# Weighing values one attention unit later in layer 0, and another order of work around the end of layer 1's attention, in a two-layer hybrid encoder on eight cores

## What was changed

Layer 0: TensorE weighs the values of unit n-1 in unit n, behind its transposes. Odd units have their own pt_hi and pt_lo, and the weighed values go to B and D in turn; ScalarE's and VectorE's part of taking them out moves one unit later too, ahead of ScalarE's squares. ScalarE's order for the query tiles has each square ahead of the copy that it followed.

Layer 1: the 40 pieces of mixer jobs are done in the first three of four units (13, 13, 14, 0). The last unit's transposes and weighing stand between pieces of the first two output jobs, and four pieces of a third job, in banks C and D, are done before those two end. The order of the channel tiles in the output jobs is 4, 5, 0, 1, 6, 2, 7, 3; the convolution's norm factor comes first, the attention's second, and from the fourth job on a job waits for the emptying of the bank pair three jobs before it.

```diff
...
 NF = 2 * T // P
 F_HI, F_LO = slice(0, NF), slice(32, 32 + NF)
 F_IN, F_HEADS = 0, 1
-F_ATTN, F_CONV, F_FFN = (6, 3), (7, 4), (8, 5)
+F_ATTN, F_CONV, F_FFN = (6, 4), (7, 3), (8, 5)
...
 FIRST_MIX = (2, 7)
-PIECES = ([5] * UNITS[0], [10] * UNITS[1])
+PIECES = ([5] * UNITS[0], [13, 13, 14, 0])
 BEFORE_WEIGH = (3, 9)
+LAG = (1, 0)
...
 
-MIX_ORDER = (0, 1, 2, 4, 5, 6, 3, 7)
+MIX_ORDER = ((0, 1, 2, 4, 5, 6, 3, 7), (4, 5, 0, 1, 6, 2, 7, 3))
 N_OUT_FIRST = 5
-EARLY = ({UNITS[0] - 6 + n: (n,) for n in range(6)}, {UNITS[1] - 2: (0, 1), UNITS[1] - 1: (2, 3, 4, 5)})
-N_EARLY = 6
+EARLY = ({UNITS[0] - 6 + n: (n,) for n in range(6)}, {UNITS[1] - 3: (0, 1), UNITS[1] - 2: (2, 3), UNITS[1] - 1: (4, 5, 6)})
+N_EARLY = (6, 7)
...
+        with ExitStack() as spare:
+            pt_hi_odd = sb("pt_hi_odd", [P, NB, UQ[0]], F32R, spare)
         h_own, own_in = sb("h_own", [P, KT, W_OWN]), sb("own_in", [P, KT, W_OWN])
         r_own, valid = sb("r_own", [P, W_OWN]), sb("valid", [P, W_OWN])
+        with ExitStack() as spare:
+            pt_lo_odd = sb("pt_lo_odd", [P, NB, UQ[0]], F32R, spare)
         mix_win = sb("mix_win", [P, KT, W_OWN])
         mix_own = sb("mix_own", [P, KT, W_OWN])
...
+        def out_half(l, m, upper):
+
+            bank = "AB"[m % 2] if l == 0 else "AB"[m % 3] if m % 3 < 2 else "CD"[upper]
+            return ps[bank][:, 512:1024] if upper and bank in "AB" else ps[bank][:, 0:512]
+
+        def spread_at(l, f):
+
+            return T + 2 * P if l and f in (F_ATTN[l], F_CONV[l]) else 0
...
+        def pt_of(l, n):
+
+            return (pt_hi_odd, pt_lo_odd) if LAG[l] and n % 2 else (pt_hi, pt_lo)
+
         def turned_in(t):
 
             return ps["D"][:, 0:T] if t == 0 else ps["A"][:, 512:512 + T]
+
+        def weighed_in(l, n):
+
+            return ps["D" if l or n % 2 else "B"][:, T:2 * T]
...
-                    mm = nc.tensor.matmul(ps[bank][:, c0:c1], by, ident[0:rows, 0:rows], start=True, stop=True)
+                    mm = nc.tensor.matmul(ps[bank][:, spread_at(l, f) + c0:spread_at(l, f) + c1], by,
+                                          ident[0:rows, 0:rows], start=True, stop=True)
...
-                if n:
-                    pe.wait_ge(o_out.sem, o_out.done(l, n - 1))
-                out = ps["D"][:, T:T + UQ[l]]
+                if n > LAG[l]:
+                    pe.wait_ge(o_out.sem, o_out.done(l, n - 1 - LAG[l]))
+                out = weighed_in(l, n)[:, 0:UQ[l]]
+                hi, lo = pt_of(l, n)
                 for b in range(NB):
                     v = v_hl[:, b, head // Q_PER_KV, :]
-                    nc.tensor.matmul(out, v, pt_hi[:, b, 0:UQ[l]], start=b == 0, stop=False)
-                    mm = nc.tensor.matmul(out, v, pt_lo[:, b, 0:UQ[l]], start=False, stop=b == NB - 1)
+                    nc.tensor.matmul(out, v, hi[:, b, 0:UQ[l]], start=b == 0, stop=False)
+                    mm = nc.tensor.matmul(out, v, lo[:, b, 0:UQ[l]], start=False, stop=b == NB - 1)
...
-                for n in range(UNITS[l]):
+                for n in range(UNITS[l] - l):
                     if n + 1 < UNITS[l]:
                         scores(l, n + 1)
                     turn(l, n, 0)
                     next_piece()
                     turn(l, n, 1)
+                    if LAG[l] and n:
+                        weigh(l, n - 1)
                     for _ in range(BEFORE_WEIGH[l]):
                         next_piece()
-                    weigh(l, n)
+                    if not LAG[l] or n + 1 == UNITS[l]:
+                        weigh(l, n)
                     for _ in range(PIECES[l][n] - 1 - BEFORE_WEIGH[l]):
                         next_piece()
...
@@ -743,39 +770,71 @@
                         if first:
                             made = (mix_lo_made, mix_hi_made)[l]
                             pe.wait_ge(made.sem, made.done(l, n))
-                        kt = MIX_ORDER[n]
-                        half = ps[s][:, 0:512] if kt < 4 else ps[s][:, 512:1024]
+                        kt = MIX_ORDER[l][n]
+                        half = out_half(l, 2 * (k - AT_OUT) + (s == "B"), kt >= 4)
                         mm = piece(s, l, k, kt, half, mix_hi, mix_lo, mix_own[:, kt, :], kt % 4 == 0, kt % 4 == 3)
                     if n == KT - 1:
                         mm.then_inc(job_done[s].sem, 1)
 
                 def attn_sums():
-                    pe.wait_ge(summed.sem, summed.done(l, 4))
-                    factor_sums("C", sum_h, n_own).then_inc(f_summed.sem, 1)
+                    pe.wait_ge(summed.sem, summed.done(l, (4, 5)[l]))
+                    factor_sums("CD"[l], sum_h, n_own).then_inc(f_summed.sem, 1)
 
                 def conv_sums():
-                    pe.wait_ge(summed.sem, summed.done(l, 5))
-                    factor_sums("D", sum_c, n_own).then_inc(f_summed.sem, 1)
-
-
-                ready("A", l, AT_OUT)
-                out_pieces("A", AT_OUT, range(N_OUT_FIRST), first=True)
-                ready("B", l, AT_OUT)
-                out_pieces("B", AT_OUT, (0,))
-                attn_sums()
-                out_pieces("B", AT_OUT, (1, 2))
-                factor_spread(l, F_ATTN[l], "C", n_own)
-                out_pieces("B", AT_OUT, range(3, N_OUT_FIRST))
-                out_pieces("A", AT_OUT, range(N_OUT_FIRST, KT - 1), first=True)
-                conv_sums()
-                out_pieces("A", AT_OUT, (KT - 1,), first=True)
-                out_pieces("B", AT_OUT, (N_OUT_FIRST,))
-                factor_spread(l, F_CONV[l], "D", n_own)
-                out_pieces("B", AT_OUT, range(N_OUT_FIRST + 1, KT))
-                for i in range(1, 4):
-                    for s in "AB":
-                        ready(s, l, AT_OUT + i)
-                        out_pieces(s, AT_OUT + i, range(KT))
+                    pe.wait_ge(summed.sem, summed.done(l, (5, 4)[l]))
+                    factor_sums("DC"[l], sum_c, n_own).then_inc(f_summed.sem, 1)
...
+                else:
+
+                    n = UNITS[l] - 1
+                    turn(l, n, 0)
+                    pe.wait_ge(*raw_loaded(l, "B", AT_OUT))
+                    out_pieces("B", AT_OUT, (0, 1), first=True)
+                    turn(l, n, 1)
+                    ready("A", l, AT_OUT)
+                    out_pieces("A", AT_OUT, (2, 3), first=True)
+                    ready("B", l, AT_OUT)
+                    out_pieces("B", AT_OUT, (2, 3))
+                    weigh(l, n)
+                    out_pieces("A", AT_OUT, (0, 1))
+                    for n in range(4, KT - 1):
+                        out_pieces("A", AT_OUT, (n,), first=True)
+                        out_pieces("B", AT_OUT, (n,))
+                    conv_sums()
+                    pe.wait_ge(*raw_loaded(l, "A", AT_OUT + 1))
+                    out_pieces("A", AT_OUT + 1, range(4))
+                    out_pieces("A", AT_OUT, (KT - 1,), first=True)
+                    out_pieces("B", AT_OUT, (KT - 1,))
+                    attn_sums()
+                    out_pieces("A", AT_OUT + 1, range(4, KT - 1))
+                    factor_spread(l, F_CONV[l], "C", n_own)
+                    out_pieces("A", AT_OUT + 1, (KT - 1,))
+                    factor_spread(l, F_ATTN[l], "D", n_own)
+                    for m in range(3, KT):
+                        (s, k), (s_freed, k_freed) = slot_of(2 * AT_OUT + m), slot_of(2 * AT_OUT + m - 3)
+                        pe.wait_ge(*raw_loaded(l, s, k))
+                        pe.wait_ge(emptied[s_freed].sem, emptied[s_freed].done(l, k_freed))
+                        out_pieces(s, k, range(KT))
...
                     root(1)
                     w_high(l)
-                    for r in (2, 3, 4):
-                        z_square(l, r)
-                        root(r)
-                        z_high(l, r - 2)
-                        w_high(l)
+                    z_square(l, 2)
+                    root(2)
+                    z_square(l, 3)
+                    z_high(l, 0)
+                    w_high(l)
+                    root(3)
+                    z_square(l, 4)
+                    z_high(l, 1)
+                    w_high(l)
+                    root(4)
+                    z_high(l, 2)
+                    w_high(l)
...
                 def pt_high(n, t):
                     act.wait_ge(turned.sem, turned.done(l, q_no(n, t)))
-                    if n:
-                        act.wait_ge(weighed.sem, weighed.done(l, n - 1))
-                    nc.scalar.copy(pt_hi[:, :, t * QT[l]:(t + 1) * QT[l]],
+                    if n > LAG[l]:
+                        act.wait_ge(weighed.sem, weighed.done(l, n - 1 - LAG[l]))
+                    nc.scalar.copy(pt_of(l, n)[0][:, :, t * QT[l]:(t + 1) * QT[l]],
                                    turned_in(t).rearrange("p (b q) -> p b q", b=NB)[:, :, 0:QT[l]]
                                    ).then_inc(pt_hi_made.sem, 1)
 
...
+                def out_low(n):
+                    act.wait_ge(weighed.sem, weighed.done(l, n))
```

(168 more changed lines are left out.)

## The computation

```python
def rmsnorm(x, g):
    xf = x.astype(jnp.float32)
    y = xf * lax.rsqrt(jnp.mean(xf * xf, axis=-1, keepdims=True) + EPS) * g.astype(jnp.float32)
    return y.astype(x.dtype)
...
def trunk(x, p, attn_norm_g, w_in, q_norm_g, k_norm_g, mix_conv_w, attn_out_g, conv_out_g,
          w_out, ffn_norm_g, w_up, ffn_conv_w, w_down, w_ple_gate, w_ple_proj):
    B, S, _ = x.shape
    cos, sin = axial_rope_tables(S)
    h = x
    for i in range(DEPTH):
        a = rmsnorm(h, attn_norm_g[i])
        z = a @ w_in[i]
        q, k, v, gb, gc, u = jnp.split(z, SPLITS, axis=-1)
...
        q = apply_axial_rope(rmsnorm(q, q_norm_g[i]), cos, sin)
        k = apply_axial_rope(rmsnorm(k, k_norm_g[i]), cos, sin)
        o_attn = bidir_gqa(q, k, v)
        o_conv = gb * dwconv3(gc * u, mix_conv_w[i])
        mixed = jnp.concatenate([rmsnorm(o_attn, attn_out_g[i]), rmsnorm(o_conv, conv_out_g[i])], axis=-1)
        h = h + mixed @ w_out[i]
        f = dwconv3(rmsnorm(h, ffn_norm_g[i]) @ w_up[i], ffn_conv_w[i])
        g, up = jnp.split(f, 2, axis=-1)
        h = h + (jax.nn.silu(g) * up) @ w_down[i]
        h = h + jax.nn.sigmoid(h @ w_ple_gate[i]) * (p[i] @ w_ple_proj[i])
    return h
```

## Baseline

| | before |
|---|---|
| median of 3 runs | 880.14 us (879.7 to 880.99) |
| profiled execution, its own time | 880.75 us |
| its span on the slowest core (core 7) | 879.0 us |
| spans of the 8 cores | 874.8 to 879.0 us |
| mean granted TensorE clock of the cores | 0.988 to 0.996 |
| TensorE (PE) busy | 849.3 us, 97% of the span |
| VectorE (DVE) busy | 546.3 us, 62% |
| ScalarE (ACT) busy | 347.5 us, 40% |

### Profiler output for the unedited kernel

One profiled execution on the slowest core, in us unless ns is written; L12 is line 12 of the kernel. 1 busy time (PEld: TensorE's weight loads), 2 busy tenths in 40 slices (PEclk: granted clock), 3 DMA queues, 4 the chain that ended last, 5 costly groups with the idle time before them and its releaser, 6 DMA issues.

```text
span 879.0 us, 12114 instructions; the slowest of 8 cores (874.8 to 879.0 us)
## 1 busy us (share of the span) xinstructions
PE 849.3 (97%) x4676; PEld 722.6 (82%) x4676; DVE 546.3 (62%) x1009; ACT 347.5 (40%) x600; POOL 16.1 (2%) x17
## 2 busy tenths in 40 slices
PE   5999999989999999999999999999999989999998
PEld 3877787768888888888888888887767889999998
DVE  5478878888877777532577776533456855633521
ACT  5337676764444444311344443322223463311210
POOL 0000000000000000000000000000130000000000
PEclk9989999999999999999999999999999988999999
DMA  9422111123223333332223333422049738998961
GB/s 260 123 79 75 56 49 48 48 64 105 96 80 100 98 102 113 115 113 72 72 96 95 97 114 132 138 72 75 22 124 325 218 100 235 285 336 252 313 216 62
DMA packets 31688, 113.75 MB, mean 129 GB/s; under 512 B 5136, under 2 KB 5648, under 8 KB 31376
## 3 DMA queue, kind: packets, MB, share of 16 engines
q1 hardware_dynamic: 31632, 112.98, 41.3%
HBM read 111.22 MB, written 0.44 MB: 127 GB/s over the span
## 4 chain that ended last, share of the span: by engine, by line
PE 82%; DVE 10%; ACT 4%; issue 2%; DMA 1%; SPq 0%; ACTq 0%; DVEq 0%
PE psA L523 10%; PE psB L523 10%; PE psB L513 9%; PE psB L514 9%; PE psB L515 9%; PE psA L513 9%; PE psA L514 9%; PE psA L515 9%; DVE pt_lo L1551 1%; DVE neg_top L1535 1%; ACT w_hi L859 1%; DVE w_lo L1223 1%; ACT probs L1003 1%; PE psD L821 1%; PE psC L821 1%
## 5 line engine op out<-in xcount | busy, mean ns | idle before, releaser
L859 ACT CAST w_hi<-raw 128x1024 fp32r<-128x1024 f32 (+1 forms) x94 | 103.2, 1098 | 116.0 <-PE psA L515 65.9
L1223 DVE TENSOR_TENSOR w_lo<-raw,w_hi 128x1024 fp32r<-128x1024 f32 (+1 forms) x94 | 122.1, 1299 | 13.2 <-ACT w_hi L859 12.9
L513 PE MATMUL psA<-in_hi,w_hi 128*128 128x512 f32 x280 | 113.3, 405 | 10.5 <-DVE w_lo L1223 10.5
L513 PE MATMUL psB<-in_hi,w_hi 128*128 128x512 f32 x280 | 114.3, 408 | 0.4 <-issue 0.4
L515 PE MATMUL psB<-in_hi,w_lo 128*128 128x512 f32 x280 | 110.2, 394 | 0.0
L514 PE MATMUL psB<-in_lo,w_hi 128*128 128x512 f32 x280 | 110.1, 393 | 0.0
L514 PE MATMUL psA<-in_lo,w_hi 128*128 128x512 f32 x280 | 109.8, 392 | 0.0
L515 PE MATMUL psA<-in_hi,w_lo 128*128 128x512 f32 x280 | 109.7, 392 | 0.0
L1113 ACT ACTIVATE mix<-mix,vc 128x512 f32<-128x512 f32 (+1 forms) x88 | 48.8, 555 | 137.5 <-DVE mix L1266 80.6
L513 PEld LDWEIGHTS psA<-in_hi,w_hi 128*128 128x128 f32 x280 | 53.0, 189 | 21.3 <-DVE w_lo L1223 10.5
L513 PEld LDWEIGHTS psB<-in_hi,w_hi 128*128 128x128 f32 x280 | 53.2, 190 | 11.8 <-issue 1.0
(11 more groups left out here) (233 smaller groups left out, 1417.0 us busy)
## 6 DMA issues: line engine op xcount, KB each, us to landing
raw<-in_w_up SPq DMA_DIRECT2D x88, 512.0 KB, 4.1
raw<-in_w_down SPq DMA_DIRECT2D x32, 704.0 KB, 6.3
raw<-in_w_in SPq DMA_DIRECT2D x36, 512.0 KB, 6.7
raw<-in_w_out SPq DMA_DIRECT2D x16, 512.0 KB, 4.4
raw<-in_w_gate SPq DMA_DIRECT2D x16, 512.0 KB, 7.1
h<-in_x SPq DMA_DIRECT2D x4, 512.0 KB, 8.9
mix<-in_w_proj SPq DMA_DIRECT2D x2, 1024.0 KB, 8.1
mix<-mix SPq DMA_DIRECT2D x20, 64.0 KB, 2.0
```

What stands on the lines that cost most here:

```text
L513: nc.tensor.matmul(out, hi_w, hi, start=first, stop=False)
L859: nc.scalar.copy(w_hi[g % PARTS][:].rearrange("p k n -> p (k n)")[:, 0:n], raw[ring_of(l, s, k)][:, 0:n]).then_inc(hi_made[s].sem, 1)
L1223: nc.vector.tensor_tensor(w_lo[i][:].rearrange("p k n -> p (k n)")[:, 0:n], raw[ring_of(l, s, k)][:, 0:n], w_hi[i][:].rearrange("p k n -> ...
```

## Expected

TensorE was taken to bound both changed stretches, with gains only from its idle time and low clock. 1.2 + 6.5 + 1.5 + 3.0 = 12.2 us of 880.1, some lost to new short waits, gave 869.0 us, range 864.5 to 875.5.

## Timing with the edit

Change in run time: -0.92%.

The changed kernel took 872.7 us (median of 4 runs) against 880.6 us for the kernel before on the same chip: a ratio of 0.9908, 95% interval 0.9894 to 0.9922, so it is faster by 0.8 to 1.1%. The forecast was 869.0, range 864.5 to 875.5.

The account below looks back on a forecast made before the run.

Parts of the forecast that it names:

- The queries: Layer 0's queries: TensorE's 1.7 us wait for ScalarE's square goes, as the next square precedes the copies; 1.2 us back.
- The attention of layer 0: Layer 0's attention: seven waits for pt_lo, 7.6 us, go; softmax keeps pace with 1.9 us of slack against 1.1; 6.5 us.
- Layer 1's idle time: End of layer 1's attention: 3.03 us of TensorE idle time filled, 1.5 us of new wait after the last spread; net 1.5.
- The clock in layer 1: Layer 1, 702 to 732 us: low clock loses 5.2 us behind idle times; filled, it stays near full; 3.0 us counted.
- The rival: Softmax chain sets the unit, 7.6 us reappear, clock falls, late emptying costs 2 us: 881; within 0.2% 0.03, slower 0.03.

## Review

### Why the prediction was right in its direction and too large in its size

The main cause of the gain, 7.9 us of 880.6, is layer 0's attention. TensorE no longer waits for VectorE's pt_lo there, because it weighs the values one unit later: with the weighing alone put back into its own unit, the last weighing of layer 0 came 4.4 us later on a core that kept its clock and 5.3 to 5.4 us later on cores that lost it behind a 1.8 us wait. ScalarE's new order for the queries gives 1.0 us on a core that kept its clock and 1.6 us on the median core: with it alone put back, the last weighing came 1.0 to 1.9 us later. Layer 1's part gives at most 1 us: with all of it put back, layer 1 took 223.6 us on the median core, against 223.6 us with it and 224.6 us in the kernel before.

The parts add up. Over all executions the median core ended at 877.0 us before and at 869.3 us after, 7.7 us sooner. With one part put back it ended 5.3 us later (the weighing), 1.4 us later (ScalarE's order) and 0.8 us later (layer 1), 7.5 us in all. On the core that ran layer 0 at full clock in both traces, 4.4 + 1.0 us make the 5.3 us by which its last weighing came sooner, within rounding.

1. The queries. Forecast: a wait of 1.7 us for a square of ScalarE goes, worth 1.2 us. Measured: 1.0 us where the clock stayed up, 1.6 us on the median core, so the size is about right. But more moved than the one wait: the three cores of before that kept their clock behind it had a second one of 0.9 us; both went, and a wait of 1.3 us came, for the head norm factors (f_wide). ScalarE's root for them ended at 50.4 us, but VectorE took it up only at 52.6 us, behind its work on k_lo and the emptying of a bank. In the kernel before, the clock fell behind the first of these waits on five of eight cores and behind the second on two more; with the new order none fell there.

2. The attention of layer 0. Forecast: 7.6 us of waits for pt_lo go and the time falls by 6.5 us, as the transposes had 1.9 us of slack in a unit. Measured: 4.4 us, and 1.0 us of clock on the cores where it had fallen. The wait for pt_lo did go completely, and the rows show no idle time of TensorE in the middle of the attention, from 103 to 163 us of the changed kernel (core 6; busy time of PE first):

```profile
71.00:103.00 32.00, 28.99 (x150) 21.57 (x149) 28.66 (x57) 20.83 (x44) 0.00 (x0) 1.00 0.21 66
103.00:163.00 60.00, 60.00 (x337) 50.34 (x336) 51.47 (x100) 46.30 (x92) 0.00 (x0) 1.00 0.17 53
...
```

   The step that failed was reading the slack from one unit, in the quiet middle, for all 16. From 71 to 103 us VectorE is busy 28.66 of 32 us: it rotates the last query tiles and makes w_lo, and its maxima for the next unit come late, so ScalarE's exponentials and TensorE's next scores do too. Of the 4.4 us of waits for ScalarE 2.9 us lie there; the other 1.5 us is one wait for the last unit's normalised scores, at 172 us. With w_lo cut to an eighth in nine jobs (the low part of those products is then not as the reference wants it) the last weighing came 4.4 us sooner and the waits for ScalarE fell from 4.4 to 1.9 us.

3. Layer 1's idle time. Forecast: 3.0 us go, 1.5 us come, a gain of 1.5 us. This is the step that failed most: the waits grew by 2.2 us, from 3.6 to 5.8 us on the slowest core. The wait that was foreseen, for the first bank to be emptied behind the last spread, came with 0.9 us. Not foreseen were three. Five jobs now end in three units instead of four, and in the second of them VectorE emptied bank A only behind the weighed values, for which it idled 1.2 us, so TensorE waited 1.8 us for a bank whose job had long ended. The last weighing waits 1.3 us, since only a few pieces stand between it and its transposes. And the output jobs end before ScalarE and VectorE have made the next stage's input: TensorE idles 0.6 + 0.8 us. With bank A emptied ahead of the weighed values, a change of one place in VectorE's order, layer 1 took 221.0 to 221.1 us on all cores, 1.3 us less than on the best cores of the changed kernel, and the slowest core ended 3.3 us sooner.

4. The clock in layer 1. Forecast: 3.0 us less. On most cores this is what happened: the stretch at half rate behind 717 us, 7 to 10 us long, went, and one of about 3 us behind the new 1.8 us wait came on five of eight. With 2.2 us more of waits and yet 0.8 us less time, the clock gave back about 3.0 us, an estimate from those two numbers. The idle time that was added took most of it, and the slowest core fell at 730 us instead.

5. The clock in layer 0. Not in the sum at all, although the profile of before shows it: the slowest core had 0.89 over the 30 us of the queries and 0.97 over the next 60 us. Both rose to 1.00, which is why the slowest core's last weighing came 8.4 us sooner, counted from the sums of the input norm, where that of a core at full clock in both kernels came 5.3 us sooner.

So the total of 11.1 us was 3 us too high. Layer 0 was forecast at 7.7 us and gave 6.4 us on the median core; layer 1 was forecast at 4.5 us and gave at most 1 us. That the time still fell into the range owes something to luck: on the slowest core, which sets it, about 3 us of layer 0's gain were clock that the forecast did not count, and without them the time would have been about 875.8 us, an estimate, just outside. The rival, that the softmax chain sets the unit and gives everything back, was true in part of four or five units of 16 and false of the rest.

### What to carry to other kernels

Read the slack of a chain from its tightest unit, not from a typical one: look for the stretches in which the engine that feeds the chain has no gap, for there a wait that is taken away comes back under another name. When work is packed into fewer units, look at the in-order queue of the engine that frees the banks: an emptying that stands behind an operation that waits costs the whole wait, and moving it one place ahead brought the median core 2.1 us, where all of layer 1's new order had brought 0.8 us. Count idle time and clock together and for every stage, since here waits of 0.9 to 1.8 us were often followed by a low clock.

### What the runs showed of the hardware

A single wait of TensorE of 1.7 to 1.8 us, with TensorE busy on both sides of it, was often followed by a stretch at the 1.2 GHz level, and often not: in the kernel without the later weighing, behind the same 1.8 us wait at 85 us, core 0 was granted 0.66 from 85 to 90 us and core 6 1.00. In the kernel before, cores 4 and 6 fell behind a wait of 0.9 us at 59 us and not behind the 1.7 us wait ahead of it. With the 1.8 us wait taken away in layer 1, all eight cores stayed at 2.4 GHz to the end of the stage, though waits of 1.3, 0.9 and 0.8 us were left. The Trainium skill ("TensorE: Matmul & The Clock Gate", Part 1: The HAM clock gate) says that a monitor sets the rate by how busy the engine has been recently, with a half rate as the lower level. The traces agree in that the granted rate was 0.50 in these stretches and each of them began behind a wait. Which cores fell was not the same from run to run, and nothing here shows why.

A low clock also hides waits: in the kernel before, cores 0, 1, 3, 5 and 7 fell behind the 1.7 us wait at 51 us and then did not wait the 0.9 us at 59 us that cores 2, 4 and 6 did. So less than half of a stretch at half rate is lost where other engines were about to be late: with the weighing in its own unit, a stretch granted 0.66 over 5 us cost core 0 1.0 us, not 1.7.

Cutting VectorE's work in layer 0's attention brought 4.4 us where the waits of TensorE that the profile names fell by 2.5: most of the rest, 1.7 us, lies at 14 places with gaps below 0.2 us, where a matmul began up to 0.34 us later behind the one before it than with the smaller load.
